# Where the halves of the rotated rows are exchanged in the mixer: a matmul with a constant matrix, or two copies from SBUF to SBUF

## What was changed

The matmul that multiplied the 32 rows by a signed exchange matrix is gone, and so are its bank and the matrix. Instead ScalarE's queue issues two transfers from SBUF to SBUF, 16 rows of 512 floats each, into two alternating scratch tiles; the sign has gone into the table of sines, and VectorE multiplies the scratch tile by it instead of the bank. The generators of all three engines have four yields in place of a wait for a bank.

```diff
@@ constants
-    for m in range(16):
-        c[m + 16, C_R1 + m] = -1.0
-        c[m, C_R1 + m + 16] = 1.0
@@
-    cs = np.concatenate([np.cos(ang), np.sin(ang)], axis=1).astype(np.float32)
+    turn = np.where(np.arange(32) < 16, -1.0, 1.0)[:, None]
+    cs = np.concatenate([np.cos(ang), turn * np.sin(ang)], axis=1).astype(np.float32)
@@ tensor_program
     def rope_first(i, dst, tok):
-        b = yield from behind.bank()
-        w.wait_ge(*at("ev", i))
-        clear(b)
-        pe.matmul(PS[0:32, b, :], C[0:32, C_R1:C_R1 + 32], dst[0:32, :], start=True, stop=True).then_inc(
-            *tick("pe", "rot", i))
-        free[b] = ("turned", i)
-        behind.leave(b)
+        for _ in range(4):
+            yield
         tok.append(i)
@@ scalar_program
     def rope_first(i, dst, tok):
-        b = yield from behind.bank()
-        behind.leave(b)
+        yield
+        e = len(ropes) % 2
+        rows = TS[:, 5 + e, :]
+        w.wait_ge(*at("ev", i))
+        if len(ropes) > 1:
+            w.wait_ge(*at("rope", ropes[-2]))
+        ropes.append(i)
+        a.dma_start(rows[0:16, :], dst[16:32, :]).then_inc(*tick(f"rot{e}", n=16))
+        a.dma_start(rows[16:32, :], dst[0:16, :]).then_inc(*tick(f"rot{e}", "rot", i, n=16))
+        for _ in range(3):
+            yield
         tok.append(i)
+    ropes = []
@@ vector_program
     def rope_first(i, dst, tok):
-        b = yield from behind.bank()
+        yield
         ap = TS[:, 5 + ropes[0] % 2, :]
         ropes[0] += 1
+        for _ in range(3):
+            yield
         w.wait_ge(*at("rot", i))
         w.wait_ge(*at("cs"))
         done()
-        tt(ap[0:32, :], PS[0:32, b, :], m["CS1"][0:32, T:2 * T], ALU.mult, "turned", i)
-        behind.leave(b)
+        tt(ap[0:32, :], ap[0:32, :], m["CS1"][0:32, T:2 * T], ALU.mult)
         tt(dst[0:32, :], dst[0:32, :], m["CS1"][0:32, 0:T], ALU.mult)
         done()
         tt(dst[0:32, :], dst[0:32, :], ap[0:32, :], ALU.add, "rope", i)
```

More of the change, by code:

```diff
@@ L2636, in build @@
         names = ["pe", "act", "dve", "pool", "c", "c2", "x0", "x1", "x2", "x3", "vs0", "vs1", "vs2", "vs3", "ib", "cs", "fm", "pos", "out",
-                 "ada0", "ada1", "row", "gp", "gn", "t0", "t1", "ga"] + [f"raw{i}" for i in range(NRAW)]
+                 "ada0", "ada1", "rot0", "rot1", "row", "gp", "gn", "t0", "t1", "ga"] + [f"raw{i}" for i in range(NRAW)]
         sems = {n: ctx.enter_context(nc.semaphore(f"s_{n}")) for n in names}
```

## The computation

```python
def partial_rope(x, positions):
    half = ROPE_DIMS // 2              # 16
    inv_freq = jnp.power(ROPE_THETA, -(jnp.arange(half, dtype=jnp.float32) * 2.0 / ROPE_DIMS))
    ang = positions.astype(jnp.float32)[:, None] * inv_freq[None, :]
    cos, sin = jnp.cos(ang)[:, None, :], jnp.sin(ang)[:, None, :]
    xf = x.astype(jnp.float32)
    x1, x2, xp = xf[..., :half], xf[..., half:ROPE_DIMS], xf[..., ROPE_DIMS:]
    out = jnp.concatenate([x1 * cos - x2 * sin, x2 * cos + x1 * sin, xp], axis=-1)
    return out.astype(x.dtype)

# in hybrid_mixer: proj = h @ w_in, split in q_a, k_a, v_a (12 heads of 128 each) and the rest
q_a = partial_rope(q_a.reshape(B, S, nh, ATT_HEAD_DIM), positions)
k_a = partial_rope(k_a.reshape(B, S, nh, ATT_HEAD_DIM), positions)
```

## Where the time went without the edit

| | |
|---|---|
| median of 3 runs | 2783.4 us |
| profiled execution, its own time | 2782.2 us |
| its span | 2780.4 us |
| TensorE matmuls, busy | 2721.3 us (98%) |
| VectorE, busy | 1316.9 us (47%) |
| ScalarE, busy | 929.5 us (33%) |
| mean granted TensorE clock | 0.988 |
| exchange matmuls, from the first to the last | 413.6 to 688.2 us |

### Its profile

How to read it: one execution, slowest core, us unless ns; L and a number is a source line. 1 busy time by engine, 2 the same in 40 slices (tenths; PEclk the granted TensorE clock), 3 DMA queues, 4 the chain that set the end, 5 groups by cost and what they waited for, 6 DMA issues and landing times.

```text
span 2780.4 us, 30734 instructions
## 1 busy us (share of the span) xinstructions
PE 2721.3 (98%) x12750; PEld 2190.6 (79%) x12754; DVE 1316.9 (47%) x1846; ACT 929.5 (33%) x1505; POOL 756.8 (27%) x627
## 2 busy tenths in 40 slices
PE   8999999999999999999999997999999999999999
PEld 7888886777777787888888765788888888888887
DVE  4343246445665544544424698463332454633323
ACT  4222233333543332422223433643222332432221
POOL 6663025443654476256700231000000000000000
PEclk9999999999999999999999997999999999999999
DMA  6543233333333254344433120023333322333332
GB/s 176 158 140 123 94 115 114 102 93 89 110 107 102 80 158 153 103 142 146 149 124 110 50 61 17 37 69 99 99 99 134 109 76 91 119 101 99 97 114 77
DMA packets 380764, 294.53 MB, mean 106 GB/s; under 512 B 14805, under 2 KB 334545, under 8 KB 380625
## 3 DMA queue, kind: packets, MB, share of 16 engines
q1 hardware_dynamic: 363632, 240.33, 28.8%
q0 software_dynamic: 16992, 52.25, 6.0%
HBM read 290.40 MB, written 2.13 MB: 105 GB/s over the span
## 4 chain that ended last, share of the span: by engine, by line
PE 86%; DVE 8%; ACT 3%; POOL 1%; DMA 1%; issue 1%; DVEq 0%; SPq 0%; ACTq 0%; POOLq 0%
PE PS L361 17%; PE PS L362 17%; PE PS L364 15%; PE PS L439 7%; PE PS L440 7%; PE PS L441 7%; PE PS L366 2%; PE PS L902 1%; PE PS L398 1%; PE PS L399 1%; PE PS L400 1%; PE PS L875 1%; DVE WL L1517 1%; DVE SCW L2120 1%; PE PS L597 1%; PE PS L572 1%
## 5 line engine op out<-in xcount | busy, mean ns | idle before, releaser
L361 PE MATMUL PS<-HH,WH 128*128 128x512 f32 x2248 | 905.7, 403 | 0.0
L362 PE MATMUL PS<-HL,WH 128*128 128x512 f32 x2248 | 877.9, 391 | 0.0
L364 PE MATMUL PS<-HH,WL 128*128 128x512 f32 x1967 | 769.1, 391 | 0.0
L1517 DVE TENSOR_TENSOR WL<-RAW,WH 128x1024 fp32r<-128x1024 f32 (+1 forms) x306 | 400.9, 1312 | 532.8 <-ACT WH L948 532.1
L361 PEld LDWEIGHTS PS<-HH,WH 128*128 128x128 f32 x2248 | 423.9, 189 | 129.4 <-issue 45.8
L362 PEld LDWEIGHTS PS<-HL,WH 128*128 128x128 f32 x2248 | 423.9, 189 | 90.5 <-issue 6.8
L948 ACT ACTIVATE WH<-RAW 128x1024 fp32r<-128x1024 f32 (+1 forms) x318 | 330.1, 1040 | 362.1 <-PE PS L366 303.1
L364 PEld LDWEIGHTS PS<-HH,WL 128*128 128x128 f32 x1967 | 370.6, 188 | 79.4
L2286 POOL TENSOR_SCALAR ADA<-ADA,CA 128x512 f32<-128x512 f32 x168 | 297.2, 1769 | 9.3 <-DMA ADA<-in_ada_w 1.8
L2283 POOL TENSOR_TENSOR ASUM<-ASUM,ADA 128x512 f32<-128x512 f32 x168 | 230.1, 1370 | 14.0
L439 PE MATMUL PS<-WHr,UH 128*128 128x512 f32 x576 | 224.1, 389 | 0.0
(11 more groups left out here) (335 smaller groups left out, 3363.2 us busy)
## 6 DMA issues: line engine op xcount, KB each, us to landing
ADA<-in_ada_w POOLq DMA_DIRECT2D x192, 256.0 KB, 3.1
RAW<-in_ffn_w_gate SPq DMA_DIRECT2D x88, 512.0 KB, 3.7
RAW<-in_ffn_w_up SPq DMA_DIRECT2D x88, 512.0 KB, 3.8
RAWD<-in_ffn_w_down SPq DMA_DIRECT2D x88, 512.0 KB, 3.5
RAW<-in_w_in SPq DMA_DIRECT2D x84, 512.0 KB, 3.7
RAW<-in_conv_w_in SPq DMA_DIRECT2D x24, 512.0 KB, 3.7
RAW<-in_attn_w_in SPq DMA_DIRECT2D x16, 512.0 KB, 3.8
RAW<-in_w_mlstm_branch SPq DMA_DIRECT2D x8, 512.0 KB, 4.0
```

Of the source, the lines that this page charges most:

```text
L361: pe.matmul(PS[:, b, :], wh[:, k, :], hi[:, k, :], start=k == 0, stop=False)
L362: pe.matmul(PS[:, b, :], wh[:, k, :], lo[:, k, :], start=False, stop=False)
L364: pe.matmul(PS[:, b, :], wl[:, k, :], hi[:, k, :], start=False, stop=False)
L1517: return v.tensor_tensor(out, x, y, op).then_inc(*tick("dve", *event))
```

## Timing with the edit

Faster: a run takes 0.86% less time than it did.

With the exchange done by transfers the kernel took 2758.9 us (median of four runs, 2757.17 to 2759.75), against 2782.6 us for the kernel before on the same chip: ratio 0.9914, 95% interval 0.9897 to 0.9931, or 23.7 us less (by the interval, 19 to 29 us). The profiled executions differ by 24.1 us in span (2780.4 and 2756.3 us).

A forecast was written before the change was run, and what follows sets the result against it. TensorE was taken to bound the kernel where the change acts, in the attention part. Savings of 28 us (matmuls) and 1 to 2 us (waits), less 1 and about 1 us, were summed as 2783 minus 29, about 2754 us; range 2745 to 2767.

The forecast's parts named there:

- One exchange is worth 1.15 us, 24 of them 28 us: Attention part, TensorE's order: each exchange matmul removed saves about 1.15 us, gap and issue time included; 24 save 28 us.
- Of TensorE's waits for ScalarE's copies just before the exchange (read as 4.9 us in two cases), 1 to 2 us would go: TensorE ahead of the exchange: of 4.9 us waiting, 1 to 2 us goes, part moves to the next instruction needing ScalarE.
- ScalarE's issues of 48 transfers hold TensorE up by about 1 us: ScalarE's queue, two thirds idle: issuing 48 transfers of 32 KB delays copies that TensorE awaits, costing about 1 us.
- Late rotations cost about 1 us, as a chunk of 9 us lies between the last key and its scores: End of each of four passes: last key and score matmul are close, some 9 us chunk between; 1 us set off.
- The way to a slower end: ScalarE stalls at each transfer pair, TensorE waits at all 24 places; at 1.4 us each, 34 us back, 2789 us; slower 0.05.

## Looking back

### Why the prediction was right in direction and 5 us too low

Measured: 2758.9 us, 23.7 us less than before (2782.6 us); predicted was 2754 us, 29 us less, in a range of 2745 to 2767. The 29 us are not even the sum of the prediction's own terms: 28 for the matmuls and 1 to 2 for waits, less 1 and 1, are 27 to 28 us. The main cause of the gain is that 24 float32 matmuls of 32 rows and 512 columns left TensorE's order, the only full engine. With such a matmul put back beside the transfers, its output unused, the kernel took 2779.7 us (ratio to before 0.9994, interval 0.9985 to 1.0003), 20.7 us more. With the matmul left out of the kernel before, its bank still asked for and no transfers in its place, it took 2758.2 us, as little as the changed kernel.

- **One exchange is worth 1.15 us, 24 of them 28 us.** This was right. TensorE's busy time fell by 28.6 us. With the mLSTM gates' wait in ScalarE's order moved one chunk later in both kernels, so that it hides less of the gain, the exchange was worth 29.8 us, 1.24 us each, with some 5 us of uncertainty in all (an estimate from the intervals of the two runs). The account also closes: 24 times 1.15 us are 27.6 us, TensorE's waits for other engines in the attention part grew by 7.6 us (6.8 to 14.4), which leaves 20.0 us, and the traces show 19.6 us there. That the price is read from gap to gap (0.97 us from the exchange's weight load to the next one, 0.23 us between two of the chunk's matmuls) and not from the recorded length of 0.59 us of one record is what made it right; the rest of the 1.15 us is that the starts just ahead of it and behind it are each 0.1 us wider than usual (611.12, 611.44, 612.41, 612.75 us around one exchange). The Trainium skill ("FP8 and Floating Point Precision", section "TensorE Precision Notes") says that a true float32 product takes four passes through the array. The trace agrees: 0.97 is 4.2 times the 0.23 us of the chunk's matmuls in the reduced type.
- **Of TensorE's waits for ScalarE's copies just before the exchange (read as 4.9 us in two cases), 1 to 2 us would go.** This is the step that failed. It was misread to begin with: the two cases are one wait, 2.2 us in the matmul's row and 2.7 us in its weight load's. And nothing went on balance: the wait moved to the next instructions that need a copy and grew, so that TensorE's waits for copies in the first of the four passes rose from 3.9 to 9.1 us. ScalarE waits there 5.75 us (6.0 before) for the gates' scans on VectorE, with the copy of a value tile behind that wait. The chain from the gates' first operation on VectorE to that copy took 15.4 us before and after (429.28 to 444.69, 427.88 to 443.29 us). It doesn't get shorter when TensorE does, so TensorE now reached the value transposes 7.6 us ahead of the copy. The first pass gained 1.3 us for its six exchanges, the three other passes 18.3 us for their 18. With the gates' wait moved four steps later the changed kernel took 2748.8 us, 10.1 us less, and its first pass 49.3 us instead of 59.1; the same move in the kernel before gave 3.9 us. The exchange loses the difference, about 6 us by these medians, to this wait. By the traces its removal is worth 1.3 us in the first pass as it stands and 9.8 us with the wait moved in both kernels (59.1 and 49.3 us); some 1.5 us of the 9.8 are the clock, of which the next point tells.
- **The lower clock.** The prediction had no term for it, and it turned out to need none. After the 7.6 us in which TensorE did nothing its granted clock was 0.50, the lower of its two levels (1.2 of 2.4 GHz), and the matmuls started 0.43 us apart for 3.4 us (443.9 to 447.3 us), about 1.6 us more than at 0.23. But the kernel before had 3.4 us of the same (437.96 to 441.37 us), after a wait of 2.2 us, so the change lost nothing by it. With the gates' wait moved in the changed kernel, the granted clock stayed at 1.00 through the whole pass, and that is a part of the 10.1 us; with the same move in the kernel before the stretch stayed. The Trainium skill ("TensorE: Matmul & The Clock Gate", section "What's actually happening") describes these two levels as a gate that recent activity opens, and the trace agrees.
- **ScalarE's issues of 48 transfers hold TensorE up by about 1 us.** Set too high, if anything: with both transfers left out the kernel took 2761.9 us (2759.2 to 2763.1), no less than with them. They landed a median 2.4 us after their issue, and VectorE came to them four steps later. The Trainium skill ("DMA: Bandwidth & Descriptors", section "Anatomy of one DMA") gives a fixed part of about 2 us, for transfers issued by GpSimd; these, issued by ScalarE, were of that order.
- **Late rotations cost about 1 us, as a chunk of 9 us lies between the last key and its scores.** The chunk was over-read: in one pass the last matmul of that chunk starts 5.44 us after the last of the chunk before it (531.75 and 526.31 us). The two last rotations of a pass run back to back on VectorE, from 529.65 to 536.5 us in one pass, and TensorE waited 2.0 us for rotations in two places. In the kernel before with only the matmul left out, and the rotations at their old places four steps earlier, these waits were absent. So the term was about 2 us, not 1. The transfers aren't the cause: with them left out and the rotations kept at their late places, 1.9 us of the waits stayed.
- **The way to a slower end** (ScalarE's order stalling TensorE at all 24 places) didn't come about; ScalarE's order stalled it at one place, by a wait that had been there before.

The traces put 19.6 us of the gain into the attention part. Another 4.5 us of the two spans lie in untouched stages, and the trace with the matmul put back shows as much there (it ended 3.4 us earlier than the kernel before although it was 1.2 us behind at the end of attention). Behind the attention part the seven traces took 2080.7 to 2085.4 us, with the matmul and without it alike, and the kernel before is at the upper end. So these 4.5 us are most likely how single executions happened to run, not the change. The 19.6 us lie inside the interval of the measured gain (19 to 29 us). That the median came within 5 us of the forecast is therefore in part luck: against 19.6 us the forecast of 29 us was 9 us too high, most of it the waits that grew. TensorE's one wait for the softmax's scaling, 1.2 us where the kernel before had 0.8 us in two, was longer in all kernels without the matmul; it wasn't tried by itself.

### What to carry to other kernels

Work taken out of the full engine is worth its start-to-start price only where nothing else sets the pace: before summing it over all places, look in each stage for a chain on the other engines that is nearly as long and does not shrink, and for waits in an in-order engine that stand ahead of what the full engine needs. Here one such wait took back some 6 of 30 us, and moving it by four steps gave 10 us for two lines per engine. A small copy between partitions went well by transfer here, where its reader came a chunk later (5.4 us and more) and the copy landed in 2.4 us.

### What the runs showed of the hardware

- A 32-row, 512-column float32 matmul holds TensorE as long as about four full 128-row matmuls of the reduced type: 0.97 us to 0.23 us.
- The issue of a transfer stands in ScalarE's queue for 0.51 and 0.61 us, yet ScalarE's own operations went on beside it in the timeline (an issue at 432.03 us beside a table load of 432.01 to 433.29 us) and the time did not change without the 48 issues.
- TensorE's granted clock went to its lower level (0.50) for 3.4 us of matmuls both after a wait of 2.2 us (kernel before) and during one of 7.6 us (kernel after), and back to 1.00 with the engine at work.
- VectorE's operations on 32 rows took 0.67 us as a rule and up to 1.77 us in places; what stretched them was not tried.
